# Hybrid GLA/retention layer with a product-key expert mixer: tile 0 begins with two of four parts published, mixed rows partly copied on chip, publishing spread, loops over tiles written out

## The chip, the cores and the metric

The kernel runs on one core of a Trainium2 chip. The metric is the device time of one execution in microseconds (us); the median of three runs stands for a version. Tables and text use these engine names: PE is TensorE (PEld its weight loads), DVE is VectorE, ACT is ScalarE, POOL is GpSimd, and SP is SyncE, which here issues DMAs only.

## The reference

One decoder layer in float32 over 1024 tokens of width 1024, with 16 meta tokens ahead of them:

```python
h = h + token_mixers(rmsnorm(h, norm1_gain), ...)   # GLA half (512 columns) and retention half (512), then @ w_out
h = h + peer(rmsnorm(h, norm2_gain), w_q, subkeys, u, v)
h = rmsnorm(h, final_gain)

def peer(xn, w_q, subkeys, u, v):
    q = (xt @ w_q).reshape(t, 8, 2, 128)
    s = einsum('thcd,hcnd->thcn', q, subkeys)            # 128 keys a side
    s_top, i_top = top_k(s, 16)
    cand = s_top[:, :, 0, :, None] + s_top[:, :, 1, None, :]
    best, pos = top_k(cand.reshape(t, 8, 256), 16)
    idx = take_along_axis(cand_idx, pos)
    g = softmax(best)
    act = gelu(einsum('td,thkd->thk', xt, u[idx]))
    return einsum('thk,thkd->td', g * act, v[idx])
```

Each token uses 8 x 16 = 128 experts. An expert is a row of `u` and a row of `v`, 8 KB together, out of 16384.

## The kernel before, in words

The tokens are cut into 8 tiles of 128 (one token a partition). The mixers run over nine tiles, 0 to 8, the first of which holds the meta tokens; tile t of the mixers gives the rows of tile t - 1 of the expert part. Tiles 0 to 2 of the mixers (`EARLY` = 2) run ahead of the first expert tile, tiles 3 to 8 beside it: the GLA half beside expert tile 0 (`WITH_GLA`), the retention half beside expert tile 1 (`WITH_RET`). Expert tiles 2 to 6 (`STEADY`) and 7 have only their own work.

**An expert tile** has 128 slots, one for each expert of a token. For slot n GpSimd issues an indirect DMA (L523) which gathers 128 rows of 8 KB, 1 MB, into a ring `rows` of `RR` = 8 buffers; VectorE multiplies the u half with `xn_cur` and sums it into `dots` (L1508); ScalarE applies Gelu (L1112), multiplies with the softmax weight in `g_cur` (L1114) and puts the result on a diagonal (L1118, ring `DR` = 4); TensorE multiplies that with the v half into PSUM (L860), which signals `row_free`, and the buffer can be gathered again. All engines run in order, slot by slot; what else is due beside a tile is written into tables by slot: `Ahead` says in which slots the next tile's work is done (load of its mixed rows, projection, query, scores, search, publishing), and `mixing` where a step of the GLA or retention generators is taken. `ACT_BEHIND`, `DVE_BEHIND` and `SP_BEHIND` shift these by slots.

**Search and publishing.** The 8 heads are cut in `PARTS` = 4 parts of two heads, 32 slots each. `route(T, part)` on VectorE finds the top 16 of each side, of their sums, and by one-hot compares the indices; it is a generator of 14 steps. `publish(T, part)` writes the part's indices (`idx_next`, L1475; semaphore `idx`), waits for ScalarE's exponentials (`ex`), and writes the part's weights (`g_next`). GpSimd's `stage` copies 16 indices at a time from `idx_next` to `idx_cur` (L512); it waits for the part. At a tile's start VectorE copies `xn_next` to `xn_cur` (L1503, semaphore `cur`) and, behind the first dot product, all of `g_next` to `g_cur` (L1514), for which ScalarE's first slot waits. The previous tile's products are added at slot 0 (L1491), its final norm comes at slot 6 (L1498), and SP then stores it.

**The head.** The order of the last early mixer tile is the string `LAST_ORDER`, which every engine walks: `g` is a step of the GLA generator, `r` one of the retention generator, `q` one of `first_route` (projection, query and scores of expert tile 0 with weights streamed from HBM), `s` a step of the search, `e` ScalarE's exponentials, `p` a publishing. Before, it has 59 `s`, two `e` of two parts each, and `pp` twice. Gathers 0 to 7 write where the early retention keeps its weights and tiles: they wait for `rg_ps` (its last projection), and from the seventh for `mixed_r` (its last step).

**Mixed rows.** A mixer tile's halves are stored to `mixed_dram` (`store_gla`, L337; `store_ret`, L341) and loaded together to `xn_next` (`load_mixed`, L356), from where TensorE transposes them (L548). For expert tile 2, SP does this in the middle of tile 1:

```python
if k == RET_STEPS - 1:
    store_ret(t)
    if t == EARLY + 1:
        sp.wait_ge(sem["cur"], 2)
        sp.wait_ge(sem["mixed_g_out"], 16 * t)
        sp.wait_ge(sem["mixed_r_out"], 16 * t)
        load_mixed(2)
```

Behind tile 1, SP loads `w_out` (L485), `w_q` (L490) and the keys (L492) to stay, and then runs its loop of mixed rows, store and residual.

**Loops.** Expert tiles 2 to 6 are a loop of the program on PE, ACT, DVE and SP (`with dve.Fori(EARLY, TILES - 1) as t`), tiles 1 to 7 one on POOL.

Of the kernel before, what the change touches and what calls it, by code (L numbers as in the profile page):

```python
# [48 lines left out]
              "s" "qsssqsssqsssqsssqsssqsssqsssqsss" "r" "sss" "q" "e" "r" "g" "pp" "r" "ss" "gg" "sss" "g" "ss" "g" "ss" "r"  # L49
              "sss" "gg" "ss" "r" "g" "sss" "r" "sss" "g" "sss" "r" "g" "ss" "r" "ss" "g" "r" "sssse" "pp")  # L50
# [20 lines left out]
class Ahead:  # L71


    def __init__(self, mix, out, residual, root, norm, rows, query, score, search, exp, publish, streamed=False, mixing=(), behind=1):
        self.mix, self.root, self.norm, self.rows, self.exp, self.publish = mix, root, norm, rows, exp, publish
# [4 lines left out]
        self.search, self.streamed, self.mixing, self.behind = search, streamed, mixing, behind  # L80

# [14 lines left out]
def paced(steps, tiles, last):  # L96
# [6 lines left out]
               score=range(45, 77, 8), search={n: 1 for n in range(52, 110)}, exp=106, publish=111)  # L103
WITH_GLA = Ahead(mix=4, out=range(8, 24, 2), residual=(26, 27), root=28, norm=30, rows=32,
                 query=[*range(36, 52, 2), *range(58, 74, 2)], score=(54, 55, 76, 77), search=spread(57, range(57, 115)),
                 exp=117, publish=120, streamed=True, mixing=paced(GLA_AT, TILES - EARLY, 121), behind=2)
WITH_RET = Ahead(mix=26, out=range(28, 44, 2), residual=(46, 47), root=48, norm=50, rows=52,
                 query=[*range(56, 72, 2), *range(77, 93, 2)], score=(74, 75, 95, 96), search=spread(57, range(77, 121)),
                 exp=122, publish=124, streamed=True, mixing=paced(RET_AT, TILES - EARLY, 121), behind=2)
# [46 lines left out]
ROUTE_STEPS = 20 // PARTS + 14  # L156

# [82 lines left out]
def program(nc, block, io, out, m, bank, mixed, rows_T, sem):  # L240
# [74 lines left out]
    def _(sp):  # L315
# [38 lines left out]

        def load_mixed(t):
            sp.dma_start(xn_next[:].unsqueeze(1), mixed.rearrange("t p d -> p t d")[:, bass.ds(t, 1), :])\  # L356
                .then_inc(sem["mixed_in"], 16)
# [104 lines left out]
        for c in range(CHUNK_BUFS):  # L462
            load_chunk(2, c)
        store(0)
# [3 lines left out]
        for n in range(SLOTS):  # L468
            streaming(2, n, WITH_RET)
            for _ in range(WITH_RET.mixing.get(n - SP_BEHIND, 0)):  # L470
# [23 lines left out]
        with sp.Fori(EARLY, TILES - 1) as t:  # L494
# [10 lines left out]
    def _(pool):  # L505
# [28 lines left out]
        with pool.Fori(1, TILES) as t:  # L534
# [3 lines left out]
    def _(pe):  # L538
# [359 lines left out]
        with pe.Fori(EARLY, TILES - 1) as t:  # L898
# [4 lines left out]
    def _(act):  # L903
# [177 lines left out]
        def exponentials_of(parts):  # L1081
            act.wait_ge(sem["shifted"], parts[-1] + 1)
            hs = slice(HP * parts[0], HP * (parts[-1] + 1))
            A(ex[:, hs, :], ex[:, hs, :], ACT.Exp).then_inc(sem["ex"], len(parts))
# [590 lines left out]
```

## Time and profile before

| | |
|---|---|
| median of 3 runs | 3078.43 us (3078.01 to 3080.11) |
| the profiled execution | 3076.92 us, its span 3075.1 us |
| granted TensorE clock, mean | 0.832 of full speed |
| busy: PE, DVE, ACT, POOL | 77%, 62%, 39%, 41% of the span |
| moved | 1180.59 MB, 384 GB/s over the span; 84.6% of 16 DMA engines' time by gathers |
| the chain that ended last | DMA 43%, PE 33%, issue 8%, DVE 8% |

The page gives busy shares by slice; a chain of waits; groups of instructions by line. "issue" is time in which an engine waited for nothing that the profile shows. Matmul ends are modelled, so a busy PE is not PE at its peak. `x8` at the end of a row's name counts merged instructions. In brackets behind a row stands the idle time ahead of it and what ended it.

### The profile page before, as it was taken

Reading aid. Unit: us, or ns where it says so; the run is one execution under the profiler, and the core shown is the slowest. Engines: PE = TensorE matmul, PEld = TensorE weight load, DVE = VectorE, ACT = ScalarE, POOL = GpSimd, SP = SyncE. Lnnn points to the kernel's source line nnn. Section 1 sums busy time; section 2 is a strip of 40 time slices with the busy share of each in tenths; the row PEclk is TensorE's granted clock in tenths of the full one; section 3 lists DMA queues with packets and bytes.
Section 4 is the critical chain, followed back from the end, with each engine's and each line's share of the span. In section 5 each row is a group of like instructions: output and inputs, shape, how many; then the busy total and the mean of one; then the engine's idle time right before and its main releaser. Section 6 shows DMA issues by size and latency. Waiting matters only on the chain.

```text
span 3075.1 us, 42131 instructions
## 1 busy us (share of the span) xinstructions
PE 2365.4 (77%) x12702; PEld 890.8 (29%) x12702; DVE 1916.0 (62%) x4600; ACT 1209.2 (39%) x3584; POOL 1255.5 (41%) x1092
## 2 busy tenths in 40 slices
PE   7986999989999728866786678666776687666665
PEld 4563455433345203411251124211331134111111
DVE  1257547866558934785568656875588557864454
ACT  3214555654444414334433343333433343343333
POOL 0002333333334325445445544454455444555553
PEclk9987999989999859966796779768886699676766
DMA  6146999999999999999999999999999999999997
GB/s 241 54 141 245 385 378 363 380 424 426 374 415 392 345 407 397 426 427 421 421 426 424 407 408 426 426 426 404 425 424 419 400 412 426 426 413 427 426 427 324
DMA packets 174258, 1180.59 MB, mean 384 GB/s; under 512 B 19089, under 2 KB 20258, under 8 KB 41650
## 3 DMA queue, kind: packets, MB, share of 16 engines
q0 software_dynamic: 147456, 1073.81, 84.6%
q1 hardware_dynamic: 26546, 103.74, 8.8%
q8 instruction: 115, 1.88, 0.2%
q14 instruction: 141, 1.16, 0.1%
HBM read 1165.94 MB, written 11.53 MB: 383 GB/s over the span
## 4 chain that ended last, share of the span: by engine, by line
DMA 43%; PE 33%; issue 8%; DVE 8%; ACT 3%; POOL 2%; SPq 2%; POOLq 0%; DVEq 0%; ACTq 0%
DMA rows<-in_peer_uv,idx_cur 40%; PE bank L860 12%; PE bank L543 9%; PE bank L786 3%; PE bank L810 3%; DVE rows L1508 3%; POOL rows L523 2%; SPq L490 1%; ACT diag L1118 1%; ACT coef L1114 1%; DMA wrv_h<-in_wrv 1%; DMA xn_next<-mixed_dram 1%; DVE topi L1397 1%; ACT acts L1112 1%; PE bank L548 1%
## 5 line engine op out<-in xcount | busy, mean ns | idle before, releaser
L860 PE MATMUL bank<-rows,diag 64*64 64x512 f32 x8192 | 1394.9, 767 | 615.1 <-ACT diag L1118 581.7
L523 POOL DMA_INDIRECT rows<-in_peer_uv,idx_cur x1024 | 1228.3, 1200 | 1543.8 <-PE bank L860 1245.8
L1508 DVE SCALAR_TENSOR_TENSOR rows<-rows,xn_cur 128x1024 f32<-128x1024 f32 x1024 | 1249.3, 1223 | 800.2 <-DMA rows<-in_peer_uv,idx_cur 798.2
L860 PEld LDWEIGHTS bank<-rows,diag 64*64 64x64 f32 x8192 | 278.3, 156 | 1586.2 <-issue 1574.0
L1112 ACT ACTIVATE acts<-dots 128x1 f32<-128x1 f32 x1024 | 206.5, 202 | 1330.6 <-DVE rows L1508 1300.8
L1118 ACT ACTIVATE diag<-cst,coef 128x64 f32<-128x64 f32 x1024 | 356.0, 348 | 107.6 <-PE bank L860 11.5
L1114 ACT ACTIVATE coef<-acts,g_cur 128x1 f32<-128x1 f32 x1024 | 301.5, 294 | 33.3
L810 PEld LDWEIGHTS bank<-xT_b,w_q 128*128 128x128 f32 x1280 | 150.8, 193 | 66.9 <-issue 58.8
L810 PE MATMUL bank<-xT_b,w_q 128*128 128x128 f32 x1280 | 166.0, 283 | 0.0
L512 POOL COPY idx_cur<-idx_next 128x16 uint32<-128x16 uint32 x64 | 27.0, 423 | 249.1 <-DVE idx_next L1475 228.3
L810 PE MATMUL bank<-xT_b,stream 128*128 128x128 f32 x768 | 97.1, 281 | 3.5 <-DMA stream<-in_peer_w_q 3.3
L810 PEld LDWEIGHTS bank<-xT_b,stream 128*128 128x128 f32 x768 | 89.5, 192 | 32.1 <-issue 27.0
L1508 DVE DVE_READ_ACCUMULATOR rows<-rows,xn_cur 128x1 f32 x1024 | 84.5, 82 | 0.0
L786 PE MATMUL bank<-w_out,xT_b 128*128 128x512 f32 x160 | 84.1, 650 | 0.0
L1112 ACT ACT_TABLE_LOAD x61 | 78.3, 1283 | 10.5 <-DVE rows L1508 9.4
L548 PE MATMUL bank<-cst,xn_next 128*128 128x128 f32 x128 | 20.0, 307 | 50.4 <-DMA xn_next<-mixed_dram 46.5
L1458 DVE TENSOR_TENSOR hot<-hot,topf 128x256 f32<-128x256 f32 x128 | 48.8, 423 | 6.7
L1427 DVE FIND_INDEX8 pos<-best,cand 128x8 uint32<-128x256 f32 x128 | 52.0, 419 | 0.0
L543 PE MATMUL bank<-wrqk_p,xT_p 128*128 128x512 f32 x96 | 50.1, 646 | 0.0
L1422 DVE MAX8 best<-cand 128x8 f32<-128x256 f32 x128 | 48.0, 416 | 0.8
L786 PE MATMUL bank<-stream,xT_b 128*128 128x512 f32 x96 | 47.1, 616 | 1.2 <-DMA stream<-in_w_out 0.9
L543 PE MATMUL bank<-wrv_p,xT_p 128*128 128x512 f32 x96 | 47.6, 619 | 0.0
(227 smaller groups left out, 1835.4 us busy)
## 6 DMA issues: line engine op xcount, KB each, us to landing
stream<-in_peer_w_q SPq DMA_DIRECT2D x48, 512.0 KB, 7.7
rows<-in_peer_uv,idx_cur POOLq DMA_INDIRECT x1024, 14.5
stream<-in_w_out SPq DMA_DIRECT2D x24, 512.0 KB, 8.3
w_q<-in_peer_w_q SPq DMA_DIRECT2D x4, 2048.0 KB, 47.2
xrow<-in_x SPq DMA_DIRECT2D x8, 512.0 KB, 11.4
h_ring<-in_x SPq DMA_DIRECT2D x8, 512.0 KB, 8.0
xn_next<-mixed_dram SPq DMA_DIRECT2D x8, 512.0 KB, 9.0
out_dram<-h_ring SPq DMA_DIRECT2D x8, 512.0 KB, 8.5
```

What stands on the lines that cost most here:

```text
L523: pool.indirect_dma_start(out=rows[:, n % RR, :], out_offset=None, in_=io["peer_uv"], in_offset=bass.IndirectOffsetOnAxis(ap=idx_cur[:, n: ...
L543: last = mm(ps[:, skip:BANK], src[:, k, :], w[:, k, skip:BANK], start=(k == 0), stop=(k == KC - 1))
L548: last = nc.tensor.transpose(banks[k // 4][:, P * (k % 4):P * (k % 4 + 1)], source[:, P * k:P * (k + 1)], ident)
L786: last = mm(out_ps(streamed)[half][:], xT_b[:, k, :], w[:, BANK * half:BANK * (half + 1)], start=(k == 0), stop=(k == KC - 1))
L810: last = mm(out_ps(streamed)[g % 2][:, P * (n % 4):P * (n % 4 + 1)], w[:, k, :], xT_b[:, k, :], start=(k == 0), stop=(k == KC - 1))
L860: product = mm(o_ps[r][HALF * i:HALF * (i + 1), :], diag[toks, n % DR, :], rows[toks, n % RR, D + BANK * i:D + BANK * (i + 1)], start=(n = ...
L1112: A(acts[:, one], dots[:, one], ACT.Gelu).then_inc(sem["gelu"], 1)
L1114: A(coef[:, one], acts[:, one], ACT.Copy, scale=g_cur[:, one]).then_inc(sem["coef"], 1)
L1118: A(diag[:, n % DR, :], fold, ACT.Copy, scale=coef[:, one]).then_inc(sem["diag"], 1)
L1427: last = V.max_index(pos3[:, h, eight], best[:, h, eight], sums[h])
L1458: last = V.tensor_tensor(hh, hh, f4[:, h, c, :].unsqueeze(1).to_broadcast([P, TOPK, TOPK]), ALU.mult)
L1508: V.scalar_tensor_tensor(rows[:, n % RR, 0:D], rows[:, n % RR, 0:D], 1.0, xn_cur[:], ALU.mult, ALU.mult, accum_out=dots[:, n:n + 1]).then_ ...
```

## The change

Parts 0 and 1 alone are searched and published in the head; parts 2 and 3 are searched in slots 2 to 45 of tile 0 and published at slots 25 and 47, their exponentials at slots 19 and 40 on ScalarE. `g_cur` is copied and waited for by part in tile 0. The queries of the head are interleaved with steps of retention (`r`). In later tiles the four parts are published in slots of their own and not at one. For expert tile 2, SP loads the GLA half only, when tile 1 has begun, and VectorE copies the retention half from `cen` to `xn_next`. All loops over tiles are written out.

```diff
 LAST_ORDER = ("ggg" "rrrr" "gggg" "rrrr" "q" "g" "qqqqqqqq" "ggg" "qq" "g" "q" "r" "qqqqqqqq" "r" "q"
-              "s" "qsssqsssqsssqsssqsssqsssqsssqsss" "r" "sss" "q" "e" "r" "g" "pp" "r" "ss" "gg" "sss" "g" "ss" "g" "ss" "r"
-              "sss" "gg" "ss" "r" "g" "sss" "r" "sss" "g" "sss" "r" "g" "ss" "r" "ss" "g" "r" "sssse" "pp")
+              "qssqssrqssqssrqssqssqssq" "e" "p" "q" "g" "r" "ss" "gg" "ss" "g" "ss" "g" "s" "r"
+              "ss" "gg" "s" "r" "g" "ss" "r" "s" "g" "r" "s" "g" "r" "e" "p" "g" "r")
+FIRST_SEARCH, FIRST_EXP, FIRST_PUBLISH = (2, 46), {19: 2, 40: 3}, {25: 2, 47: 3}
...
-               score=range(45, 77, 8), search={n: 1 for n in range(52, 110)}, exp=106, publish=111)
+               score=range(45, 77, 8), search={n: 1 for n in range(52, 110)}, exp=106, publish=range(111, 123, 3))
...
-                 exp=117, publish=120, streamed=True, mixing=paced(GLA_AT, TILES - EARLY, 121), behind=2)
+                 exp=117, publish=range(119, 127, 2), streamed=True, mixing=paced(GLA_AT, TILES - EARLY, 121), behind=2)
...
-                 exp=122, publish=124, streamed=True, mixing=paced(RET_AT, TILES - EARLY, 121), behind=2)
+                 exp=122, publish=range(124, 128), streamed=True, mixing=paced(RET_AT, TILES - EARLY, 121), behind=2)
...
+        def load_mixed_gla(t):
+            sp.dma_start(xn_next[:, 0:512], mixed[t, :, 0:512]).then_inc(sem["mixed_in"], 16)
...
         for c in range(CHUNK_BUFS):
             load_chunk(2, c)
+        sp.wait_ge(sem["cur"], 2)
+        sp.wait_ge(sem["mixed_g_out"], 16 * (EARLY + 1))
+        load_mixed_gla(EARLY)
         store(0)
...
                     store_ret(t)
-                    if t == EARLY + 1:
-                        sp.wait_ge(sem["cur"], 2)
-                        sp.wait_ge(sem["mixed_g_out"], 16 * t)
-                        sp.wait_ge(sem["mixed_r_out"], 16 * t)
-                        load_mixed(2)
...
-        with sp.Fori(EARLY, TILES - 1) as t:
+        for t in range(EARLY, TILES - 1):
...
-        with pool.Fori(1, TILES) as t:
+        for t in range(1, TILES):
...
             pe.wait_ge(sem["mixed_in"], 16 * (T + 1))
+            if streamed and T == EARLY:
+                pe.wait_ge(sem["mixed_here"], 1)
...
         def tile(t, at=None, mixing=None, first=False):
-            act.wait_ge(sem["g_cur"], t + 1)
+            if not first:
+                act.wait_ge(sem["g_cur"], PARTS * (t + 1))
             for n in range(SLOTS):
                 one = slice(n, n + 1)
+                if first and n % PW == 0:
+                    act.wait_ge(sem["g_cur"], n // PW + 1)
...
+                if first and n in FIRST_EXP:
+                    exponentials_of(FIRST_EXP[n])
...
                 V.tensor_tensor(cen[:], cen[:], r["gate"][:], ALU.mult).then_inc(sem["mixed_r"], 1)
+                if t == EARLY + 1:
+                    dve.wait_ge(sem["mixed_r"], t)
+                    V.tensor_copy(xn_next[:, 512:1024], cen[:]).then_inc(sem["mixed_here"], 1)
...
+        def copy_gates(part):
+            slots = slice(PW * part, PW * (part + 1))
+            dve.wait_ge(sem["g_next"], part + 1)
+            V.tensor_copy(g_cur[:, slots], g_next[:, slots]).then_inc(sem["g_cur"], 1)
...
+            rest = spread(ROUTE_YIELDS * 2 + 1, range(*FIRST_SEARCH)) if first else {}
...
-                if n == 0:
-                    if not first:
-                        dve.wait_ge(sem["coef"], SLOTS * t)
+                if n == 0 and first:
+                    for part in range(2):
+                        copy_gates(part)
+                elif n == 0:
+                    dve.wait_ge(sem["coef"], SLOTS * t)
                     dve.wait_ge(sem["g_next"], PARTS * (t + 1))
-                    V.tensor_copy(g_cur[:], g_next[:]).then_inc(sem["g_cur"], 1)
+                    V.tensor_copy(g_cur[:], g_next[:]).then_inc(sem["g_cur"], PARTS)
+                for _ in range(rest.get(n, 0)):
+                    next(first_routing, None)
+                if first and n in FIRST_PUBLISH:
+                    publish(0, FIRST_PUBLISH[n], first=True)
+                    copy_gates(FIRST_PUBLISH[n])
...
-                if n == at.publish:
-                    for _ in routing:
-                        pass
-                    for part in range(PARTS):
-                        publish(t + 1, part)
+                if n in at.publish:
+                    publish(t + 1, at.publish[n])
...
-        with dve.Fori(EARLY, TILES - 1) as t:
+        for t in range(EARLY, TILES - 1):
```

The loops of PE and ACT change in the same way.

## Rows read from the trace of the kernel before

**Rows 1.** The page: busy tenths of TensorE and GB/s in 40 slices of 76.9 us

```profile
PE   7986999989999728866786678666776687666665
...
GB/s 241 54 141 245 385 378 363 380 424 426 374 415 392 345 407 397 426 427 421 421 426 424 407 408 426 426 426 404 425 424 419 400 412 426 426 413 427 426 427 324
```

**Rows 2.** Windows: stretch, length, busy us (instructions) of PE, PEld, DVE, ACT, POOL, PEclk, DMA share, GB/s

```profile
640.00:660.00 20.00, 15.10 (x60) 5.63 (x57) 9.16 (x18) 7.77 (x21) 4.67 (x4) 0.66 1.01 426
760.00:780.00 20.00, 14.81 (x65) 5.68 (x64) 12.05 (x22) 5.15 (x16) 4.10 (x5) 0.91 0.86 354
780.00:800.00 20.00, 20.00 (x85) 7.05 (x82) 4.65 (x10) 8.69 (x23) 5.13 (x6) 1.00 0.87 315
```

**Rows 3.** Timeline of VectorE in the head: start, us, instruction [idle before <-releaser]

```profile
190.79 0.87 DVE L1392 MAX8 top<-cand 128x8 f32<-128x128 f32 x4 [24.55 <-ACT cand L1075]
...
202.85 0.69 DVE L1454 TENSOR_TENSOR hot<-cand,cst 128x512 f32<-128x512 f32 x1
...
207.83 0.87 DVE L1392 MAX8 top<-cand 128x8 f32<-128x128 f32 x4 [0.17 <-DVE cand L1462]
...
274.15 1.22 DVE L1508 SCALAR_TENSOR_TENSOR rows<-rows,xn_cur 128x1024 f32<-128x1024 f32 x1
```

**Rows 4.** Timeline of TensorE in the head

```profile
208.42 1.88 PE L543 MATMUL bank<-wrg_h,xT 128*128 128x512 f32 x4
...
225.12 2.02 PE L644 MATMUL bank<-gqs,gT 64*128 64x64 f32 x16 [7.01 <-DVE gqs L1224]
...
277.81 1.99 PE L860 MATMUL bank<-rows,diag 64*64 64x512 f32 x8 [22.25 <-ACT diag L1118]
```

**Rows 5.** Timeline of ScalarE in the head

```profile
208.62 0.60 ACT L1071 ACTIVATE cand<-bank 128x512 f32<-128x512 f32 x1 [8.65 <-PE bank L810]
...
219.37 1.28 ACT L1084 ACT_TABLE_LOAD   x1 [6.66 <-DVE ex L1438]
...
249.20 0.38 ACT L1037 ACTIVATE r_o_h<-bank 128x256 f32<-128x256 f32 x1 [1.00 <-PE bank L765]
```

**Rows 6.** Windows of tile 0: the early slots, and slots with a search

```profile
274.00:420.00 146.00, 142.19 (x728) 61.29 (x728) 75.19 (x141) 90.37 (x213) 49.82 (x46) 0.97 0.96 383
520.00:620.00 100.00, 100.00 (x552) 42.71 (x550) 87.14 (x253) 61.73 (x148) 38.94 (x38) 1.00 0.97 376
```

**Rows 7.** Gathers (L523) issued in 280 to 420 us, then in 520 to 660 us

```profile
L523 POOL DMA_INDIRECT rows<-in_peer_uv,idx_cur x42: 932/1030/1960, 280.6 to 418.9; - x42
...
DMA to landing us min/median/max: 5.5/8.5/9.9
...
L523 POOL DMA_INDIRECT rows<-in_peer_uv,idx_cur x46: 932/942/1950, 522.2 to 656.2; - x46
```

**Rows 8.** Waits: engine line <- releaser: us in total, times, longest us

```profile
POOL rows L523 <- issue: 226.3, 353, 8.8
...
POOL idx_cur L512 <- issue: 20.5, 5, 4.2
...
DVE xn_cur L1503 <- issue: 17.4, 4, 4.5
```

**Rows 9.** Timeline of SP's DMA issues, tile 1

```profile
756.65 0.34 SPq L341 DMA_DIRECT2D mixed_dram<-r_cen_p  x1
```

**Rows 10.** Timeline of TensorE at the transposes of tile 1 and of tile 2

```profile
772.15 1.94 PE L548 MATMUL bank<-cst,xn_next 128*128 128x128 f32 x8 [5.19 <-DMA xn_next<-mixed_dram]
...
1151.85 1.97 PE L548 MATMUL bank<-cst,xn_next 128*128 128x128 f32 x8 [41.26 <-DMA xn_next<-mixed_dram]
```

**Rows 11.** Windows at tile crossings, and one in the middle of a tile

```profile
2407.00:2447.00 40.00, 24.89 (x132) 6.11 (x128) 22.25 (x37) 16.00 (x49) 20.50 (x17) 0.66 0.97 377
2733.00:2768.00 35.00, 22.25 (x116) 4.66 (x112) 22.05 (x36) 16.18 (x50) 18.17 (x16) 0.74 0.99 400
1470.00:1750.00 280.00, 209.06 (x1216) 72.34 (x1216) 195.66 (x492) 105.23 (x352) 136.97 (x117) 0.80 1.01 425
...
2733.00:2738.00 5.00, 4.10 (x20) 0.67 (x16) 2.46 (x4) 1.84 (x7) 3.04 (x4) 0.54 0.94 341
```

More of the change, by code:

```diff
@@ L74, in __init__ @@
     def __init__(self, mix, out, residual, root, norm, rows, query, score, search, exp, publish, streamed=False, mixing=(), behind=1):
-        self.mix, self.root, self.norm, self.rows, self.exp, self.publish = mix, root, norm, rows, exp, publish
+        self.mix, self.root, self.norm, self.rows, self.exp = mix, root, norm, rows, exp
+        self.publish = {n: i for i, n in enumerate(publish)}
         self.out = {n: i for i, n in enumerate(out)}
@@ L80, in __init__ @@
         self.search, self.streamed, self.mixing, self.behind = search, streamed, mixing, behind
+        assert max(self.publish) < SLOTS
     def use_of(self, c):
@@ L156 @@
 ROUTE_STEPS = 20 // PARTS + 14
+ROUTE_YIELDS = 14
 class Memory:
@@ L897, in _ @@
         pe.wait_ge(sem["sc"], 12)
-        with pe.Fori(EARLY, TILES - 1) as t:
+        for t in range(EARLY, TILES - 1):
             tile(t, STEADY)
@@ L1079, in exponentials, with exponentials_of @@
             A(ex[:], ex[:], ACT.Exp).then_inc(sem["ex"], PARTS)
[L1081 to L1084, printed above, removed]
+        def exponentials_of(part):
+            act.wait_ge(sem["shifted"], part + 1)
+            hs = slice(HP * part, HP * (part + 1))
+            A(ex[:, hs, :], ex[:, hs, :], ACT.Exp).then_inc(sem["ex"], 1)
         def final_root(t):
@@ L1152, in _ @@
         steps = dict(g=gla(EARLY), r=ret(EARLY), q=first_route())
-        halves = iter((range(0, 2), range(2, 4)))
+        part = iter(range(2))
         for which in LAST_ORDER:
             if which == "e":
-                exponentials_of(next(halves))
+                exponentials_of(next(part))
             elif which in steps:
@@ L1161, in _ @@
         tile(1, WITH_RET, chain.from_iterable(ret(t) for t in range(EARLY + 1, TILES + 1)))
-        with act.Fori(EARLY, TILES - 1) as t:
+        for t in range(EARLY, TILES - 1):
             tile(t, STEADY)
@@ L1561, in first_route @@
                 yield
-        routing = chain.from_iterable(route(0, part, True) for part in range(PARTS))
-        steps = dict(g=gla(EARLY), r=ret(EARLY), q=first_route(), s=routing)
+        first_routing = chain.from_iterable(route(0, part, True) for part in range(PARTS))
+        steps = dict(g=gla(EARLY), r=ret(EARLY), q=first_route(), s=first_routing)
         published = iter(range(PARTS))
@@ L1573, in _ @@
         tile(1, WITH_RET, chain.from_iterable(ret(t) for t in range(EARLY + 1, TILES + 1)))
-        with dve.Fori(EARLY, TILES - 1) as t:
+        for t in range(EARLY, TILES - 1):
             tile(t, STEADY)
@@ L1584 @@
  rqk_ps rope roped kz rv_ps rv rg_ps gate_r rT_ps rT rqx att_r kv_r_ps or_ps o_r R_new hmean centred sq_r hss_r hroot_r hrstd_r
- scaled_r mixed_r mixed_r_out
+ scaled_r mixed_r mixed_here mixed_r_out
  used mixed_in x_again oT_ps oT out_ps h sk_in gain2_in gainf_in w_out_in w_q_in y stored idx staged row_free dot xn2 x2T_ps x2T qT q_ps
```

## The prediction

> **What bounds the kernel now.** I read the profile from coarse to fine. The 40 slices come first [rows 1]: from the seventeenth on the core moves some 425 GB/s in most slices while TensorE is busy 6 or 7 tenths, so the gathers of expert rows pace most of the 3075.1 us. Where less is moved a change can gain: in the first three slices, in which no gather runs, the fourth (245 GB/s), and the dips between the fifth and the sixteenth. TensorE's row stands at 9 in the fifth to eighth slice: there it is the bound, and the windows of 20 us show that this ends at 640, where it falls to 15.1 of 20 [rows 2]. From there DMA is the bound again, with a dip at 760 to 800 (354 and 315 GB/s).
>
> In the head VectorE searches the four parts of tile 0, 17.0 us each (the first starts at 190.79, the second at 207.83) [rows 3]. Parts 0 and 1 are published together when both are done, and then comes the tail of tile 2's GLA and retention steps, mixed with parts 2 and 3; the first dot product starts at 274.15. TensorE waits 7.01 us for `gqs` before 225.12, and 22.25 us for its first product with expert rows, at 277.81 [rows 4].
>
> In the steady tiles the waits show "issue" idle ahead of `xn_cur` on VectorE, 17.4 us in 4 times, and ahead of `idx_cur` on GpSimd, 20.5 us in 5 [rows 8]: 4.3 and 4.1 us a time, at the jumps back of the loops.
>
> **The tile starts with two parts.** Taken from ahead of the first dot product: the search of parts 2 and 3, 2 x 17.0 = 34 us of VectorE. That isn't the gain, since other work is late next. I walk through the new order:
> - Part 0 is done at 207.8 as before. VectorE publishes its indices at once, then waits for the exponentials. ScalarE comes to these only behind its copy of the last queries (at 208.62, now some 2 us later, as two quarters of the `wrg` projection, 1.88 each, stand between the queries and partly fill waits there) and a table load of 1.28 [rows 4, 5]: until about 212.8. Queued behind that waiting instruction are the copy into `gqs`, for which TensorE waits, and the search of part 1. ScalarE then copies two groups of scores and `gT`, so `gqs` is there near 216, and TensorE's attention steps begin at 217 and not at 225.1.
> - From 225.12 to the last copy of `o_r` at 249.20 it took 24 us [rows 4, 5], with a little waiting for VectorE in it. New: 217 + 23 = 240. VectorE has the 17 us of part 1 and some 6 us of steps of its own to do in that time, and fits.
> - From 240: states, one search step, centring, some 5 us; two squares, three table loads of 1.28 (root, exponential of part 1, root again), seven operations of 0.69, and the small ones between, some 11.4 us; `xn_cur`, 0.7. The first dot product starts near 257.
> That is 17 us before 274.15. Bounds: if `gqs` is no earlier, 249.2 + 17 = 266, a gain of 8; without the table waits and with no stall between, 252, a gain of 22. I take the walk itself, 17.
>
> GpSimd issues gathers 0 to 5 some 17 us earlier, from 208. Worth nothing: they wait in the ring for the first dot product, and the seventh waits for the last retention step in both orders. They pass nothing on SP's queue but the last streamed chunks, already in flight.
>
> **The 34 us come back inside tile 0**, in slots 3 to 45, with two exponentials on ScalarE (two table loads each, 1.28) and two publishings. There VectorE is busy 75.2 of 146 us [rows 6]; with 34 more it is at 75%. The window 520 to 620 has the same search with a step in nearly each slot, VectorE at 87.1 of 100, and TensorE still at 100. A gather of the early slots lands 8.5 us after its issue [rows 7], and the ring holds eight slots of some 3.2 us, so dot products have over ten us of slack. This slack is what covers the search; without it all 34 count. I price it at 3 us (bounds 0 and 34), near the window that has the same mixture.
>
> A rule speaks against this. In the trace 42 gathers of the early slots, without search, take 1030 ns in the median, and 46 of the searched stretch 942 ns [rows 7], so the search doesn't hold them up. The Trainium skill, SBUF — State Buffer, section "Who interferes with whom", says that a VectorE instruction with two SBUF inputs, or in a two-port mode, contends with GpSimd for the ports they share. By that rule the moved one-hot compares and products would hold GpSimd's issues up, and the sum would be some 7 us higher. As a mechanism of this kernel, from rows: at most four operations of 0.69 a part and the copies of gates, for two parts 6 to 7 us, if all reaches the chain. The two medians don't show it; it stays as a rival.
>
> **The third tile's mixed rows.** Before, the retention half is stored at 756.65 [rows 9] and then loaded again with the GLA half, and TensorE stands 5.19 us at its transposes, at 772.15 [rows 10]. New: the GLA half is loaded when tile 1 has begun (`cur` 2), ahead of the first store, which waits for slot 6 of tile 1 anyhow; nothing that is due stands behind it on SP's queue. The retention half is one VectorE copy, at most 0.69, which is done nine us ahead of need. Gain 5.2; its bounds are 0 (DMA, the bound around it, could have absorbed it) and the transfer lost there, (1 - 354/425) x 20 + (1 - 315/425) x 20 = 8.5 us [rows 2]. I take 5. The wait of 41.26 us before 1151.85 [rows 10] stays: that load stands behind the `w_q` loads on SP in both orders.
>
> **The written-out loops.** Around a jump of all engines the window 2407 to 2447 moves 377 GB/s, against 425 in the middle of a tile [rows 11]: (1 - 377/425) x 40 = 4.5 us of transfer lost. The like windows of the other three jumps lose 1.6, 4.7 and 3.9, so the four lose 14.7. A fifth, into the last tile, where GpSimd alone jumps, loses 2.1 (400 GB/s in 35 us), 1.0 of it in the five us behind that jump (341). So a crossing with no jump costs 1.1, and the gain is 14.7 - 4 x 1.1 + 1.0 = 11.3. Bounds: 14.7 - 4 x 2.1 = 6.3, and 14.7 + 2.1 = 16.8. I take 11. Spreading the publishings and ScalarE's waits by part costs nothing: these are the same few operations, beside gathers, and the first part of the next tile is still out when GpSimd comes to it. If that cover is gone, the price is the length of one search step, 1 to 2 us a tile.
>
> **Sum.** 17 - 3 + 5 + 11 = 30 us. The profiled execution took 3076.9 us (span 3075.1 and 1.8 around it), so 3046.9; the median of the three runs is 1.5 above it: 3048.4, rounded to 3048. Behind tile 0 all is carried in order, so an earlier start passes through. 0.2%, 6.2 us, is about the least that a measurement of this kernel can tell from no change.
>
> **Rivals.**
> 1. Tile 0 takes the start back: the in-order waits of the mixing steps meet the search, or the head's new waits for exponentials take it, and the 17 - 3 = 14 us are gone. For: VectorE is idle 71 of 146 us in the early slots [rows 6] though gathers have landed, so it stands in line for ScalarE and TensorE, and a later search step makes that line longer. Against: the window 520 to 620. Time 3048 + 14 = 3062. Chance 0.12.
> 2. The loops give nothing, because straight code stalls as often for its next block. For: GpSimd's gathers have 226.3 us of "issue" idle in 353 times, the longest 8.8 [rows 8], most of it not at jumps. Against: these are there with the loops too, and the crossing without a jump of VectorE is better. 3048 + 11 = 3059. Chance 0.09.
> 3. GpSimd is held up by the moved search: 3048 + 7 = 3055. Chance 0.04.
> 4. Slower: in slots 2 to 46 the search makes TensorE late, and its granted clock follows. In the window 640 to 660 it was busy 15.1 of 20 and was granted 0.66, between its levels of 1.2 and 2.4 GHz [rows 2]; the early slots have 0.97 [rows 6]. With half of the search exposed (17 us) and a clock of 0.85 over those 146 us (26 us), 43 - 33 (the three gains) = 10: 3088. It decides once over 33 us are lost there. For: this is TensorE's stretch. Against: the slack above. Chance 0.04.
> Small mishaps that leave it within 0.2% have 0.05.
>
> **Numbers.** The forecast has 0.66; its own range, from the bounds, which won't all fall on one side, is 3036 to 3058. The range 3036 to 3064 takes in rivals 1 to 3 and leaves out the rest, under 2 in 10. Faster by over 0.2%: 0.66 + 0.12 + 0.09 + 0.04 = 0.91; within it 0.05; slower 0.04.
>
> **What would show it.** First dot product near 257 and first product near 261; TensorE full through the early slots; no wait at tile 1's transposes; no 4 us "issue" before `xn_cur` and `idx_cur`, and the crossings at 415 GB/s or so. It is wrong if the dot product starts after 266, if TensorE has gaps in tile 0, or if the crossings still lose 4 us.

## The result, and the profile after

The changed kernel takes 3026.8 us (median of 4 runs, 3023.9 to 3030.5) against 3078.2 of the kernel before (4 runs, 3077.5 to 3080.1): a ratio of 0.9833, with an interval of 0.9816 to 0.985, so 51 us less, where 30 were forecast. The profiled execution took 3023.9 us, with a span of 3021.9, 53.2 under the span of before. The page's slices of the changed kernel: TensorE, its granted clock, and GB/s.

```profile
PE   7997999989999838766886678667776677666675
PEclk9998999989999869866897789778986798767756
GB/s 245 47 223 301 379 372 348 406 425 425 409 405 397 355 381 427 426 426 426 427 426 427 426 417 426 427 426 418 425 427 420 424 414 426 427 413 427 427 427 317
```

Against [rows 1] the fourth slice moves 301 instead of 245 GB/s: expert rows are read earlier. The fourteenth and fifteenth keep a dip (355 and 381), which the last experiments below are about.

The length of a tile, from one copy into `xn_cur` on VectorE to the next, says where the 53.2 us went. In us, worked out from the timelines of both kernels:

| | start | tile 0 | 1 | 2 | 3 | 4 | 5 | 6 | 7 and the end |
|---|---|---|---|---|---|---|---|---|---|
| before | 273.4 | 412.7 | 392.3 | 367.8 | 325.3 | 325.5 | 326.2 | 322.0 | 329.9 |
| after | 245.8 | 411.7 | 387.1 | 358.9 | 321.9 | 321.1 | 322.1 | 322.2 | 331.0 |
| less | 27.6 | 1.0 | 5.2 | 8.9 | 3.4 | 4.4 | 4.1 | -0.2 | -1.1 |

VectorE in the head of the changed kernel, timeline:

```profile
206.69 0.19 DVE L1490 SCALAR_TENSOR_TENSOR idx_next<-cand 128x32 uint32<-128x32 f32 x1
...
211.84 0.49 DVE L1236 COPY gqs<-bank 128x128 f32<-128x128 f32 x2 [0.66 <-ACT gT L977]
...
245.84 0.69 DVE L1523 COPY xn_cur<-xn_next 128x1024 f32<-128x1024 f32 x1
246.56 1.23 DVE L1529 SCALAR_TENSOR_TENSOR rows<-rows,xn_cur 128x1024 f32<-128x1024 f32 x1
```

TensorE there:

```profile
215.14 1.16 PE L649 MATMUL bank<-gqs,gT 64*128 64x64 f32 x16
...
226.05 0.49 PE L769 MATMUL bank<-r_v_h,r_att_h 128*128 128x128 f32 x2
...
250.22 1.99 PE L867 MATMUL bank<-rows,diag 64*64 64x512 f32 x8 [15.55 <-ACT diag L1128]
```

ScalarE's last copy of `o_r`:

```profile
229.49 0.39 ACT L1044 ACTIVATE r_o_h<-bank 128x256 f32<-128x256 f32 x1 [0.39 <-PE bank L770]
```

Part 0 is published at once, and the attention steps begin at 215.14, ten us before [rows 4], with no gap ahead of them: the 7.01 us of `gqs` are gone. `gqs` is there some three us ahead of need, and TensorE's own earlier work sets the start. Their sixteen products take 1.16 us, 2.02 before. From there to the last copy of `o_r` it takes 14.4 us, and 24.1 before [rows 4, 5]; from that copy to the first dot product 17.1. Windows of 5 us of the kernel before (the three last columns are the granted clock, the DMA share and GB/s):

```profile
225.00:230.00 5.00, 4.88 (x29) 4.38 (x30) 4.57 (x30) 0.00 (x0) 3.14 (x4) 0.50 0.33 87
...
240.00:245.00 5.00, 5.00 (x17) 3.65 (x17) 4.28 (x9) 0.77 (x2) 0.00 (x0) 0.50 0.81 338
```

And of the changed kernel:

```profile
215.00:220.00 5.00, 5.00 (x37) 3.81 (x37) 4.69 (x25) 0.00 (x0) 0.50 (x1) 1.00 1.01 415
220.00:225.00 5.00, 5.00 (x24) 3.10 (x22) 4.79 (x19) 0.60 (x1) 0.00 (x0) 1.00 1.00 423
```

Before, the same work ran in part at 1.2 GHz (0.50; the windows between 225 and 250 have 0.50, 0.77, 0.91, 0.50 and 0.50); now all of it runs at 2.4 (1.00). A window over the early slots of tile 0, in the changed kernel:

```profile
246.00:392.00 146.00, 141.78 (x724) 61.30 (x728) 103.86 (x271) 95.59 (x218) 52.78 (x47) 0.97 0.96 384
```

The gathers issued in about that time (ns min/median/max):

```profile
L528 POOL DMA_INDIRECT rows<-in_peer_uv,idx_cur x42: 939/964/1971, 253.0 to 391.2; - x42
```

VectorE has 29 us more to do than in [rows 6], and TensorE is as full (141.8 of 146, clock 0.97). The crossings into tiles 4, 5 and 6, in windows from 16 us ahead of the start to 24 behind it:

```profile
1709.50:1749.50 40.00, 25.17 (x136) 5.96 (x128) 23.64 (x40) 17.05 (x53) 19.75 (x17) 0.70 1.01 421
2030.50:2070.50 40.00, 25.30 (x129) 5.12 (x129) 24.43 (x39) 16.46 (x50) 18.89 (x16) 0.70 1.01 424
2352.60:2392.60 40.00, 25.05 (x128) 5.03 (x128) 24.31 (x39) 16.52 (x50) 21.51 (x17) 0.72 1.01 425
```

What is left of TensorE's waits for mixed rows at the transposes (us in total, times, longest):

```profile
PE bank L553 <- DMA xn_next<-mixed_dram: 42.1, 1, 42.1
```

The crossings into tiles 3 to 6 move 421 to 426 GB/s and lose next to nothing; `xn_cur` and `idx_cur` no longer stand among the waits for "issue". The 5.19 us at tile 1's transposes [rows 10] are gone, and the long wait at tile 2's is there still.

### The profile page after: what moved, and what is told of

Same layout as the page of the kernel before. It is cut to its first block, busy times and chain, and to the rows that moved or that the text cites. A ratio compares the mean times of both kernels' runs of the same rounds, so it can differ in the third digit from the quotient of the medians.

```text
span 3021.9 us, 39086 instructions
## 1 busy us (share of the span) xinstructions
PE 2360.8 (78%) x12702; PEld 886.9 (29%) x12702; DVE 1918.5 (63%) x4604; ACT 1217.2 (40%) x3592; POOL 1286.8 (43%) x1092
## 4 chain that ended last, share of the span: by engine, by line
DMA 41%; PE 36%; issue 7%; DVE 6%; ACT 3%; POOL 3%; SPq 2%; POOLq 0%; ACTq 0%; DVEq 0%
DMA rows<-in_peer_uv,idx_cur 39%; PE bank L867 13%; PE bank L548 11%; PE bank L793 4%; PE bank L817 3%; POOL rows L528 3%; DVE rows L1529 3%; SPq L495 1%; ACT diag L1128 1%; ACT coef L1124 1%; DMA wrv_h<-in_wrv 1%; ACT acts L1122 1%; DVE topi L1412 1%; PE bank L658 1%; DMA xn_next<-mixed_dram 1%
## 5 line engine op out<-in xcount | busy, mean ns | idle before, releaser
L528 POOL DMA_INDIRECT rows<-in_peer_uv,idx_cur x1024 | 1257.2, 1228 | 1498.5 <-PE bank L867 1150.3
```

The lines of the kernel that those rows point to most:

```text
L528: pool.indirect_dma_start(out=rows[:, n % RR, :], out_offset=None, in_=io["peer_uv"], in_offset=bass.IndirectOffsetOnAxis(ap=idx_cur[:, n: ...
```

## The experiments

**One part at a time.** Four kernels have one part each, built on the kernel before. loops_only:

```diff
-        with dve.Fori(EARLY, TILES - 1) as t:
+        for t in range(EARLY, TILES - 1):
```

and likewise for the other four engines.

> The kernel before with all loops over tiles written out and nothing else. Theory: of the 53.2 us between the two profiled spans the loops gave about 14 to 16 us: 10.6 in tiles 3 to 7, and some 5 of the 8.9 us by which tile 2 is shorter. Expected 3063 us, first dot product unchanged at 274, tile 2 shorter by 5 to 9 us, tiles 3 to 6 near 322 us. Rival: tile 2 is shorter because of the spread publishing or the earlier load of mixed rows; then this kernel gains 11 us and tile 2 keeps 367.8 us less one jump.

It took 3057.6 us against 3077.6 of before, ratio 0.9934 (0.9918 to 0.9951): 20 us, more than the 14 to 16 expected here and than the 11 of the prediction. Tiles 3 to 5 have the lengths of the changed kernel (321.9, 321.1, 322.4), and tile 2 is 7.0 us shorter.

head_only has the new order of the head and the two parts searched in tile 0, with the loops, the load of mixed rows and the publishings of before.

> The kernel before with the new head alone: two parts published ahead of tile 0, the others searched in it; loops, mixed rows and the publishing of later tiles as before. Theory: first dot product at 246.6 as in the changed kernel, 27.6 us earlier, all of it carried to the end: 3050 to 3051 us. Rival: part of it is given back, since tile 0 or 1 meets another limit; then over 3055.

3055.5 us, ratio 0.9933 (0.9914 to 0.9952), some 5 us above what was expected. Tile 0 is 411.7 us long, tiles 1 to 5 within 1 us of before, so the tiles don't give it back, as the rival had it. The head is 4.4 us longer than in the changed kernel (`xn_cur` at 250.25), and TensorE's timeline shows where:

```profile
211.85 3.46 PE L834 MATMUL bank<-stream,cand 128*128 128x128 f32 x16 [3.33 <-DMA stream<-in_subkeys_T]
```

And in the changed kernel:

```profile
208.87 2.02 PE L834 MATMUL bank<-stream,cand 128*128 128x128 f32 x16 [0.52 <-DMA stream<-in_subkeys_T]
```

The last streamed keys came 2.8 us later, and behind that gap the sixteen products took 3.46 us and not 2.02, at a clock of 0.66 in the window 210 to 215. The two together are the 4.4 us by which the attention steps start later (219.55).

mixed_only:

```diff
+        sp.wait_ge(sem["cur"], 2)
+        sp.wait_ge(sem["mixed_g_out"], 16 * (EARLY + 1))
+        load_mixed_gla(EARLY)
         store(0)
...
+                if t == EARLY + 1:
+                    dve.wait_ge(sem["mixed_r"], t)
+                    V.tensor_copy(xn_next[:, 512:1024], cen[:]).then_inc(sem["mixed_here"], 1)
```

> The kernel before with the retention half of the third tile copied on chip and nothing else. Theory: tile 1 takes 387 us instead of 392.3 and the wait of 5.19 us at its transposes is gone: 3073 us. Rival: the DMA-bound stretch behind it absorbs the 5 us: 3078, no change.

3072.7 against 3077.6 us, ratio 0.9982 (0.9972 to 0.9991); tile 1 is 387.4 us long, 4.9 less.

publish_only:

```diff
-                  exp=117, publish=120, streamed=True, mixing=paced(GLA_AT, TILES - EARLY, 121), behind=2)
+                  exp=117, publish=range(119, 127, 2), streamed=True, mixing=paced(GLA_AT, TILES - EARLY, 121), behind=2)
```

and so for the other two plans.

> The kernel before with the four publishings of a later tile in slots of their own and nothing else. Theory: nothing, 3078 within 1 us. Rival: it is what shortens tile 2, since the first slots of a tile are staged in time: 3 to 5 us faster, and tile 2 shorter than 367.8 us.

3078.7 us, ratio 1.0002 (0.9993 to 1.0012): nothing. By medians the four parts give 20.0 + 22.1 + 4.9 - 1.1 = 46 us, and all together 51. The late keys in head_only's profiled execution (4.4 us) would account for most of the rest; that its other executions had them too is not shown.

**Why the attention stretch is short.** gqs_late is the changed kernel with six steps of part 1's search ahead of the copy into `gqs`; gqs_later has eleven there.

```diff
-              "qssqssrqssqssrqssqssqssq" "e" "p" "q" "g" "r" "ss" "gg" "ss" "g" "ss" "g" "s" "r"
+              "qssqssrqssqssrqssqssqssq" "e" "p" "q" "ssssss" "g" "r" "gg" "g" "g" "s" "r"
```

> The changed kernel with six steps of the search of part 1 moved ahead of the copy into gqs (the search and all other work are the same, only the order on VectorE differs). TensorE then stands some 5 to 8 us before its attention steps. Theory (the clock): the granted clock falls to its lower level behind that gap, and the stretch from the start of the attention steps to the last copy of o_r takes 20 to 24 us and not 14.4; the first dot product comes 8 us or more later than 246.6. Rival (the stretch is set by VectorE's steps between, not by the clock): it takes 14 to 16 us, and with the search steps out of the way less.

> Eleven search steps of part 1 stand ahead of the copy into gqs (six in gqs_late). If the head's attention stretch is short because TensorE comes to it without a gap and at full clock: gqs near 223.5, a gap of 8 to 10 us before the steps, granted clock near 0.5 in the five us behind it, the output pieces at line 769 at 0.79 instead of 0.49 us, the stretch from the first step to the last o_r copy 19 to 24 us (14.4 in the changed kernel, 16.0 in gqs_late with a gap of 3.5), the first dot product at 260 to 265, the run at 3038 to 3043. Rival, the stretch is short because fewer search steps are mixed into it: 14 to 16 us whatever the gap, the first dot product near 256, the run at 3034 to 3036. Both: tiles 0 to 7 keep their lengths within 2 us.

gqs_late took 3029.7 us. TensorE's timeline, and a window:

```profile
218.18 1.16 PE L649 MATMUL bank<-gqs,gT 64*128 64x64 f32 x16 [3.54 <-DVE gqs L1236]
```

```profile
220.00:225.00 5.00, 5.00 (x17) 3.37 (x16) 4.34 (x17) 0.00 (x0) 0.00 (x0) 0.67 1.00 424
```

The last copy of `o_r` is at 234.17: 16.0 us instead of 14.4. That is far from the 20 to 24 of the theory and at the edge of the rival's 14 to 16, so this run alone settles nothing. gqs_later took 3038.1 us. TensorE's timeline:

```profile
225.00 2.02 PE L649 MATMUL bank<-gqs,gT 64*128 64x64 f32 x16 [9.69 <-DVE gqs L1236]
...
239.41 0.49 PE L769 MATMUL bank<-r_v_h,r_att_h 128*128 128x128 f32 x2
```

Two windows of 5 us in the same stretch:

```profile
225.00:230.00 5.00, 5.00 (x29) 4.50 (x30) 2.24 (x6) 0.00 (x0) 0.00 (x0) 0.50 0.26 110
...
235.00:240.00 5.00, 5.00 (x29) 3.67 (x28) 0.00 (x0) 1.36 (x3) 0.00 (x0) 1.00 0.00 0
```

The last copy is at 242.85, so the stretch takes 17.9 us: neither the 19 to 24 of the theory nor the 14 to 16 of the rival. The gap ahead of the stretch costs itself and 3.5 us of lower clock, and from 235 the windows show the full clock again.

gqs_late_warm is gqs_late with nine matmuls of 128x512, whose result nothing reads, ahead of the step that waits for `gqs`.

```diff
+            if which == "g" and gs == 15:
+                pe.wait_ge(sem["sc"], 4)
+                for _ in range(WARM):
+                    mm(bank[4][:], m["wga"][:, 0:8, :].rearrange("p k c -> p (k c)"), m["wgqk"][:, 0, :], start=True, stop=True)
```

> As gqs_late, with nine dummy matmuls of TensorE (128x512, into a bank that nobody reads then) in the gap. Theory (the clock): the clock stays at its upper level, the stretch takes 14 to 16 us again, and the first dot product comes 5 us or more ahead of that of gqs_late though its work is no less. Rival: no difference between the two but for the time of the dummies.

3035.0 us. The keys came 3.17 us late, and the nine, 7.89 us long, stood in the way: the steps began at 226.28, and the first dot product came 6.5 us behind that of gqs_late and not 5 us ahead of it. TensorE's timeline:

```profile
226.28 1.16 PE L650 MATMUL bank<-gqs,gT 64*128 64x64 f32 x16
```

But from there it took 14.4 us to the last copy, as in the changed kernel, with a clock of 1.00 in each window from 215 to 245. VectorE's order is that of gqs_late (16.0 us), so what differs is TensorE's gap.

Of 24.1 - 14.4 = 9.7 us, 6.2 were then open. TensorE's timeline of before has a second wait:

```profile
237.27 0.46 PE L674 MATMUL bank<-v_g,att_g 128*128 128x128 f32 x2 [1.77 <-DVE S_mid L1240]
...
243.30 0.79 PE L764 MATMUL bank<-r_v_h,r_att_h 128*128 128x128 f32 x2
```

From 237.27 to the last copy it took 11.9 us; gqs_later does the same in 7.6 (from 235.28). So 4.4 are lower clock (0.50 in both windows from 240 to 250, with TensorE busy all through them) and 1.9 the wait with what is ahead of it. Three kernels add small VectorE operations on a buffer that nothing reads: dense_late (built on gqs_later) and dense_early (on the changed kernel) behind each GLA and retention step, smid_late (on gqs_later) thirty of them ahead of `S_mid` alone.

```diff
+            if gs >= 16 and which in "gr":
+                for _ in range(DENSE):
+                    dve.wait_ge(sem["extra"], extra)
+                    V.tensor_scalar(m["dense"][:], m["dense"][:], 1.0, None, ALU.mult).then_inc(sem["extra"], 1)
+                    extra += 1
```

> gqs_later, with seven small VectorE operations (on a buffer that nothing reads) behind each GLA and retention step from gqs on, some 1.5 to 2 us a step: VectorE about as full in the stretch as it was before (22.6 of 24 us). Theory, the open 6.2 us are VectorE's mixed-in work, which makes TensorE wait in the stretch and so lowers its clock a second time: 21 to 26 us from the first attention step (near 225) to the last o_r copy, output pieces at line 769 at more than 0.49 us. Rival, they are something else: 18 to 19 us as in gqs_later (17.9).

> The changed kernel, with four such operations behind each GLA and retention step from gqs on, about 1 us a step, 10 us in the stretch, beside the search steps that are there. Theory, as in dense_late, with no gap before: VectorE, busy 12.7 of 15 us there, becomes the bound, the stretch is 18 to 24 us (14.4 without). Rival, the gap before is needed for the slow stretch: 14 to 17 us. In both the run is longer than 3024 by what the stretch and the steps behind it gain, 8 to 16 us, and the tiles keep their lengths.

> gqs_later with 30 small VectorE operations of 0.28 us ahead of S_mid alone, so that S_mid comes some 8 us later, as it did before the change (236.3). Theory, the wait for S_mid costs itself and lowers TensorE's clock for the output pieces: a wait of 1 to 3 us at line 679, the granted clock at 0.5 to 0.6 some five us behind it, pieces at line 769 at 0.79 us, and 22 to 25 us for the stretch (17.9 in gqs_later, 24.1 before). Rival, the wait costs only itself: pieces at 0.49 us, the stretch 19 to 20.5 us.

dense_late (3049.8 us) has 17.9 us in the stretch, and dense_early (3041.7 us) 15.0: the theory fell. The operations queue behind the steps for which TensorE waits, and what they lengthen comes after the stretch (in dense_early a wait of 5.70 us for `R_prev`). Yet dense_late shows the clock fall a second time:

```profile
240.00:245.00 5.00, 5.00 (x26) 3.69 (x25) 4.39 (x18) 1.15 (x3) 0.00 (x0) 0.90 0.00 0
245.00:250.00 5.00, 5.00 (x21) 3.09 (x19) 4.62 (x16) 0.38 (x1) 0.00 (x0) 0.50 0.00 0
```

From the first attention step (227.19) to that fall the timeline shows no wait of TensorE, and the last copy was at 245.10, so it cost the stretch little. So such a fall can come with no wait right ahead of it. smid_late, 3038.8 us, TensorE:

```profile
224.76 2.02 PE L651 MATMUL bank<-gqs,gT 64*128 64x64 f32 x16 [9.32 <-DVE gqs L1238]
...
236.98 0.46 PE L681 MATMUL bank<-v_g,att_g 128*128 128x128 f32 x2 [0.88 <-DVE S_mid L1254]
...
241.18 0.49 PE L771 MATMUL bank<-r_v_h,r_att_h 128*128 128x128 f32 x2
```

The last copy is at 244.62: 19.9 us, 2.0 more than gqs_later, and the pieces at 0.49 us. So a late `S_mid` gives the 1.9 us ahead of the second half, and no lower clock behind. Its wait was 0.88 us here and 1.77 before. What lowered the clock for the 4.4 us of before stays open.

**Is there slack in tile 0?** more_search adds two operations of 0.69 us, whose result nothing reads, to each of the search steps there.

```diff
                     next(first_routing, None)
+                    for _ in range(2):
+                        dve.wait_ge(sem["extra"], extra[0])
+                        V.tensor_tensor(junk[:, 0:512], xn_cur[:, 0:512], xn_cur[:, 0:512], ALU.mult).then_inc(sem["extra"], 1)
```

> The changed kernel with two further VectorE operations of 0.69 us behind each search step of parts 2 and 3 in tile 0, so the search there costs some 34 + 40 us (their result is not used). Theory (slack covers it): tile 0 takes at most 5 us more than 411.7, since VectorE stays under 95% busy in the early slots and dot products have ten us of slack. Rival (the mixing steps pass it on): tile 0 is longer by 15 to 40 us.

3022.7 us, no longer than the changed kernel, and tile 0 is 412.1 us long. Its window over the early slots of tile 0:

```profile
246.00:392.00 146.00, 142.20 (x728) 61.31 (x728) 136.62 (x324) 95.19 (x217) 53.41 (x47) 0.97 0.96 385
```

And its gathers in that time:

```profile
L528 POOL DMA_INDIRECT rows<-in_peer_uv,idx_cur x42: 934/1076/1888, 252.6 to 390.6; - x42
```

VectorE is busy 136.6 of 146 us and TensorE still 142.2. So the slack behind the gathers would have covered twice the search.

**Whose jump is it?** Four kernels have one or three of the loops written out, on the kernel before: SP's; GpSimd's; VectorE's; those of TensorE, ScalarE and VectorE. The edit is that of loops_only for the engines named.

> The kernel before with only SP's loop written out. Theory: 3 of the 7 us by which tile 2 is shorter in loops_only come from the load of mixed rows, which stands behind SP's entry into its loop: the load is issued 53 us and not 56.7 us after the start of tile 2, the transposes of TensorE come 3 us earlier in the tile, and the kernel gains 3 us: 3074.5. Rival: the load is late because of the queue of w_q, in either form: no change, and the 7 us belong to the other engines' jumps.

> The kernel before with GpSimd's loop alone written out; the other four engines still jump. All five written out gave 20 us, SP's alone 0.9 (within its interval of nothing). Theory, a crossing is as long as its latest engine, and VectorE's jump ahead of xn_cur (4.4 us) is still there: 0 to 5 us, near 3074, tiles 3 to 5 still 325 to 326 us long. Rival, GpSimd's jump stops the gathers and they are what paces the tiles: 10 us or more, 3066 or under, tiles 3 to 5 at 323 or shorter. Either way the last crossing, which only GpSimd jumps, gives its 1 us.

> The kernel before with VectorE's loop alone written out. Theory, the 20 us of the loops are VectorE's 17.4 us of idle ahead of xn_cur in four times: with them gone the crossings move 415 GB/s or more, tiles 3 to 5 are 322 to 323 us long, and the run is at 3058 to 3062. Rival, the other engines' jumps take its place, since the longest one counts: 3068 to 3076, and a wait of about 4 us at another engine right behind each crossing (ScalarE's diag or TensorE's product).

> The kernel before with the loops of TensorE, ScalarE and VectorE written out, those of SP and GpSimd kept. Theory, the compute engines' jumps are the whole: 3056 to 3059, as with all five written out (3057.6), tile 2 near 361 us. Rival, GpSimd's and SP's jumps come to the fore once the others are gone: 3062 to 3068, with the idx_cur waits of 4 us now in front of late gathers, and tile 2 near 365.

| written out | us | before | ratio (interval) | tiles 2 to 5, us |
|---|---|---|---|---|
| SP | 3074.9 | 3075.8 | 0.9996 (0.9986 to 1.0006) | 367.0, 325.3, 325.4, 326.3 |
| GpSimd | 3074.8 | 3076.3 | 0.9996 (0.9986 to 1.0005) | 365.5, 325.4, 325.6, 326.0 |
| VectorE | 3060.1 | 3076.8 | 0.9945 (0.9929 to 0.9962) | 362.1, 321.9, 321.4, 322.1 |
| TensorE, ScalarE, VectorE | 3059.7 | 3076.8 | 0.9947 (0.9931 to 0.9964) | 361.2, 321.9, 321.1, 322.5 |

VectorE's loop alone gives 16.7 of the 20 us, and each of tiles 3 to 5 its whole 3.4 to 4.1. One of pool_only's waits:

```profile
DVE xn_cur L1503 <- issue: 17.1, 4, 4.3
```

Its window at the crossing into tile 5:

```profile
2079.60:2119.60 40.00, 25.07 (x128) 6.46 (x128) 22.05 (x37) 16.14 (x49) 18.93 (x16) 0.66 0.96 381
```

dve_only, the same two views, the wait first:

```profile
POOL idx_cur L512 <- issue: 17.7, 5, 4.0
```

Then the window:

```profile
2067.60:2107.60 40.00, 24.80 (x129) 5.21 (x129) 24.44 (x39) 16.36 (x50) 19.84 (x17) 0.73 1.00 414
```

GpSimd idles 17.7 us at five of its six jumps and it costs next to nothing: gathers that are out cover four us. VectorE's four us are not covered by anything. The 414 GB/s there, against 424 in the changed kernel, are perhaps what is left between this kernel and loops_only (2.5 us by medians, inside the intervals).

**The mixed rows of the fourth tile.** TensorE waits 42.15 us for them in tile 2, and SP's timeline of the changed kernel says why:

```profile
1048.83 38.22 SPq L495 DMA_DIRECT2D w_q<-in_peer_w_q  x4
1087.09 10.69 SPq L497 DMA_DIRECT2D skT<-in_subkeys_T  x1
1097.83 1.19 SPq L363 DMA_DIRECT2D xn_next<-mixed_dram  x1
```

mixed_ahead puts that load ahead of `w_q`; both adds a wait of GpSimd's first gathers for the last streamed keys; w_q_last puts the store of tile 1 and the residual load of tile 3 ahead of `w_q` as well:

```diff
+        sp.wait_ge(sem["cur"], EARLY + 1)
+        load_mixed(EARLY + 1)
+        store(EARLY - 1)
+        sp.wait_ge(sem["stored"], 16 * EARLY)
+        load_residual(EARLY + 1)
         for g in range(4):
```

> The changed kernel, with the mixed rows of the fourth tile loaded ahead of the w_q groups on SP's queue (once tile 2 has begun). If TensorE's wait of 42 us for these rows costs transfer (327 to 361 GB/s in the windows around 1100 to 1140, against 425): tile 2 shorter by 6 to 9 us (358.9 now), the wait gone or under 5 us, 3018 to 3021. Rival, DMA is the bound around it and the w_q bytes have to be moved anyway: tile 2 within 2 us of 359, 3025 to 3028.

> mixed_ahead, and GpSimd's first six gathers wait for the last scores of the streamed keys (sc 4). If the first gathers hold up the streamed keys (TensorE waited 3.3 us for them in head_only and 0.5 in the changed kernel): no wait for the keys above 0.5 us, the first dot product between 245.0 and 246.3, the run within 1 us of mixed_ahead, and its runs closer together. Rival, the later gathers come late themselves: the first dot product waits for a row, and the run is 2 us or more above mixed_ahead.

> The changed kernel, with the mixed rows of the fourth tile, the store of the second and the residual rows of the fourth all ahead of the w_q groups on SP's queue. If the transfer lost around 1100 to 1140 is there only because these rows land behind w_q: no wait over 5 us at the transposes of tile 2 for the loads, no wait of VectorE for the residual, 415 GB/s or more in each window of 20 us from 1060 to 1160, tile 2 at 350 to 353 us (358.9 in the changed kernel), the run at 3017 to 3021. Rival, the wait moves on once more, to the w_q or skT rows themselves, which land some 6 us later: tile 2 at 356 us or more, 3024 or more, and a new wait for them.

mixed_ahead: 3026.3 us, ratio 0.9840 (0.9827 to 0.9854), tile 2 at 361.9 us: nothing gained. TensorE's wait fell to 8.69 us, and VectorE got one in its place, in its timeline:

```profile
1150.61 0.69 DVE L1390 TENSOR_TENSOR h_ring<-h_ring,bank 128x512 f32<-128x512 f32 x1 [28.67 <-DMA h_ring<-in_x]
```

The window in which it ends:

```profile
1140.00:1160.00 20.00, 6.41 (x36) 2.13 (x40) 9.39 (x17) 5.57 (x18) 2.83 (x3) 0.51 0.55 218
```

The residual rows wait for the store, the store for the bytes of `w_q` and `skT` ahead of it, and VectorE's dot products stand behind the residual. w_q_last: 3017.9 us (3015.3 to 3024.7), ratio 0.9815 (0.9802 to 0.9829). SP's DMA issues:

```profile
1048.38 0.33 SPq L363 DMA_DIRECT2D xn_next<-mixed_dram  x1
1068.45 0.34 SPq L388 DMA_DIRECT2D out_dram<-h_ring  x1
1083.35 0.33 SPq L367 DMA_DIRECT2D h_ring<-in_x  x1
1083.72 18.45 SPq L500 DMA_DIRECT2D w_q<-in_peer_w_q  x4
```

The same window as above:

```profile
1140.00:1160.00 20.00, 11.14 (x49) 2.31 (x46) 8.75 (x15) 8.97 (x23) 6.27 (x5) 0.51 1.01 425
```

Tile 2 is 351.3 us long, 7.6 less than in the changed kernel, and all windows from 1060 to 1160 move 422 to 425 GB/s; a wait of 5.77 us at the transposes is left. By its median it is 9 us under the changed kernel, and 6.7 when each is taken against the kernel before of its own rounds (58.1 us less, and 51.4). The intervals against the kernel before overlap a little, so the tile's length says it more surely than the ratio.

both: 3027.8 us, 0.9845 (0.9831 to 0.9858). The keys were waited for 0.35 us and the start was at 244.9, against 244.4 in mixed_ahead, where no wait for the keys shows: holding the gathers back gives nothing when the keys are on time, and its runs were no closer together (3023.7 to 3032.4).

## Why the prediction was wrong, step by step

- **Publishing part 0 alone**: the wait went, as said. `gqs` near 216 was forecast and came at 211.84, the attention steps at 217 and came at 215.1: 1.9 us.
- **"New: 217 + 23 = 240"** failed; it is one of two errors, of 8.7 us each. The 24 us of before were taken for work; 9.7 of them were TensorE at 1.2 GHz and its wait for `S_mid`. The windows over 225 to 250 would have shown it ahead of time: a clock of 0.50 in 225 to 230 and in 240 to 250. The forecast took away the gap of 7.01 us ahead of the stretch, and kept the lower clock that stood behind it. The stretch took 14.4, 8.7 less than the 23 of the sum. Shown: 3.5 us come back with a gap of 9.7, and 1.9 with a late `S_mid`. Read from the rows, but not brought back by any run: the 4.4 us of lower clock in the second half, whose cause stays open.
- **"17 us" from the last `o_r` to the first dot product**: 17.1. So the start gave 27.6 us, 17 + 1.9 + 8.7.
- **Tile 0, priced at 3 us**: nothing, 1.0 less. The slack was the right reason; more_search shows it was twice as wide as needed, and the price put on it was caution.
- **GpSimd held up by the moved search** (rival 3): the medians were 1030 ns before without search and 964 after with it, and no time was lost. With 33 us of two-input VectorE work more the median is 1076 ns. The Trainium skill, SBUF — State Buffer, section "Who interferes with whom", has a VectorE instruction with two SBUF inputs contend with a GpSimd instruction that reads SBUF; in direction the last number agrees, and at 0.1 us for each of 42 gathers it is far from the chain.
- **Mixed rows, 5 us**: 5.2 in the changed kernel, 4.9 by medians alone.
- **Loops, "14.7 - 4 x 1.1 + 1.0 = 11.3"**, failed: 20.0, the other error of 8.7. The deduction of 1.1 for a crossing without a jump came from the crossing into the last tile, and that one is special: it moves 405 GB/s in the changed kernel too, while the other four now move 421 to 426. The 1.0 for GpSimd's own jump was wrong as well: pool_only gave nothing that can be measured, and its tile 6 took 321.5 us against 322.0. Without the deduction the transfer lost would still have given no more than 15.7. What was missed besides is that VectorE, not the DMA, is what the crossing waits for: its 17.4 us of idle [rows 8] would have been the better estimate, and dve_only gave 16.7. Tile 2 has 3 us more than a jump's worth; they go with VectorE's loop too (362.1 in dve_only), by a way that the runs don't show.
- **Early gathers, "worth nothing", passing "nothing on SP's queue but the last streamed chunks, already in flight"**: true of the order, open as to the worth. The keys' load was issued some 4 us ahead of the first gather (204.21 and 208.16 in the changed kernel, 204.86 and 208.83 in head_only). Yet in three of the kernels with the new head TensorE waited over 3 us for the keys (3.33, 3.17, 3.73), in the others up to 1.8, and in the eight with the head of before 1.2 at most. That the gathers delay them fits this but is not shown, and what decides between the kernels is open.
- **Publishing spread, nothing**, and **the wait of 41 us stays**: both as said. That wait was worth 7.6 us, if both loads behind `w_q` are moved.
- The rivals had no case above the forecast on the fast side, and both errors lay there: the clock was weighed only as something that could be lost (rival 4). That rival's 26 us also reckon from a clock of 1.00; from the 0.97 of its own rows a fall to 0.85 is 21.

## What to carry to other kernels

A stretch that is copied into a sum takes the clock with it: read the granted clock of that very stretch in fine windows, and when the change removes the gap ahead of it, price it at the rows of the full clock too. Price a jump by the idle time of the engine for which the others wait, not by transfer lost around it and not by adding up all engines' idle; writing out that engine's loop alone may be enough. When a load is taken from behind a large one and nothing moves, look for the next load in the same queue before concluding that the time can't be had.

## What the runs showed of the hardware

A jump back at the end of a loop body of some 320 us costs VectorE 4.4 us and GpSimd 4.1 [rows 8]. The Trainium skill, Runtime: NRT & Kernel Launch, section "Instruction fetch mechanics", says that a taken branch out of the fetched instructions makes the engine wait for the fetch of its target. The traces agree in that both engines stand idle at these jumps and VectorE's idle goes when its loop is written out; that the time is a fetch they don't show. Only VectorE's reached the end. Straight code cost nothing that can be seen here: the instruction queues of the changed kernel moved 2.48 MB in 200 packets, and 3.04 MB in 256 before, and the crossings without jumps lost nothing.

A gap of 3.5 us ahead of TensorE's attention steps was followed by a window at 0.67 and 1.6 us of lost time, one of 9.7 us by windows at 0.50 and 0.77 and 3.5 us, and from 235 on the windows show 1.00 again. In dense_late the clock fell to 0.50 with no wait of TensorE in the 16 us ahead. The same load of keys kept TensorE waiting anywhere from nothing to 3.7 us, beside the same first gathers.
